# Attention projection by column halves, earlier router, later small transfers and warm-up on zeros in a two-block transformer kernel

## What was changed

- The three small transfers for the relative bias are issued by GpSimd after the first half of the first weight piece has landed, six more after its second half; the constants go one piece later.
- TensorE runs five matmuls on zeros before the first product.
- The second token tile's output projection runs all pairs for columns 0 to 511, then all pairs for the rest, with a signal after each; VectorE adds the residual and takes the statistics of each half on its own.
- ScalarE evicts both transposed halves of the first tile, where VectorE had one; one `repeat` matmul stands after the first logits instead of two, none after the second instead of two.
- The top-four choice is made for each tile on its own, the first ahead of the second tile's logits. The rank product waits for the second tile only in its last matmul.
- Places are formed by one operation instead of two, and the gates are multiplied and summed after the first selection.
- In every one-column Newton step, two multiplications become one operation. This helper serves all the layer and RMS norms.

```diff
...
@@ -66,7 +65,7 @@
     put("flip", np.eye(P)[::-1])
     put("before", p[:, None] < p[None, :])
     put("ones", 1.0)
-    put("slot", p[None, :] % CAP)
+    put("slot", p[None, :] % CAP + 0.5)
     put("expert", np.arange(N_EXP)[None, :])
     put("item", np.arange(EXTRA)[None, :])
     put("item64", CAP * np.arange(EXTRA)[None, :])
@@ -403,7 +402,7 @@
                 sp.dma_start(a_place(0)[:, part], a_w_in[0, :, part]).then_inc(attn_w[0] if j else first_in, 16)
             for p in range(1, 8):
                 sp.dma_start(a_place(p), a_w_in[p, :, :]).then_inc(attn_w[p % 8], 16)
-                if p == 1:
+                if p == 2:
                     sp.dma_start(cst[:, :], consts[:, :]).then_inc(rest_in, 16)
             sp.wait_ge(xT_lo, 2)
             sp.dma_start(x_tok, x.rearrange("(t p) d -> p t d", p=P)).then_inc(x_in, 16)
@@ -432,7 +431,7 @@
             for g in range(2):
                 sp.wait_ge(lo_ready, OUT1 + 2 * g + 2)
                 load_piece(A_OUT[g])
-            sp.wait_ge(out_ps, NT)
+            sp.wait_ge(out_ps, NT + 1)
             load_piece(SPLIT_X)
             for n in range(SPLIT_FIRST, SPLIT_LAST + 1):
                 load_piece(n)
@@ -484,10 +483,13 @@
 
         @block.gpsimd
         def _(pool):
+            pool.memset(at(2048, 512), 0.0).then_inc(zeros_ready, 1)
+            pool.wait_ge(first_in, 16)
             pool.dma_start(bucket_sb, buckets[:, :]).then_inc(rel_in, 16)
             pool.dma_start(behind_sb, behind[:, :]).then_inc(rel_in, 16)
             pool.dma_start(relb_sb, rel_bias[:, :]).then_inc(rel_in, 16)
 
+            pool.wait_ge(attn_w[0], 16)
             fc = ffn_conv.rearrange("j (f p) -> (j f) p", p=P)
             pool.dma_start(vrow_a[:, :], fc[0:P, :]).then_inc(vrow_in, 16)
             pool.dma_start(vrow_b[0:4, :], fc[P:132, :]).then_inc(vrow_in, 16)
@@ -564,6 +566,13 @@
                     yield last
 
 
+            def repeat(b, n, a=None, v=None):
+
+                for _ in range(n):
+                    mm(bank[b][:, :], ident if a is None else a, cst[:, 0:512] if v is None else v, start=True, stop=True)
+
+            pe.wait_ge(zeros_ready, 1)
+            repeat(0, 5, at(2048, P), at(2048, 512))
             pe.wait_ge(xT_hi, 1)
             pe.wait_ge(xT_lo, 1)
 
@@ -639,13 +648,13 @@
                         pe.wait_ge(proj_act, 2 * j)
                         values(j - 1)
 
-            def out_part(q, t):
+            def out_part(q, t, halves=(0, 1)):
 
                 pe.wait_ge(lo_ready, OUT1 + q + 1)
                 for h in (2 * q, 2 * q + 1):
                     hi, lo = (like(v, OUT1 + q)[:, h % 2, :] for v in (w_hi, w_lo))
                     a_hi, a_lo = (v[:, h, t * P:(t + 1) * P] for v in (o_hi, o_lo))
-                    for g in range(2):
+                    for g in halves:
                         cols = slice(g * 512, (g + 1) * 512)
                         for k, (a, w) in enumerate(((a_hi, hi), (a_hi, lo), (a_lo, hi))):
                             last = mm(bank[OUT_BANKS[2 * g + t]][:, :], a, w[:, cols], start=h == 0 and k == 0,
@@ -665,16 +674,12 @@
             out_part(3, 0).then_inc(out_ps, 1)
             pe.wait_ge(proj_act, 2 * PAIRS)
             pe.wait_ge(exp_ready, H)
-            for q in range(PAIRS - 1):
-                out_part(q, 1)
-            out_part(PAIRS - 1, 1).then_inc(out_ps, 1)
-
-            def repeat(b, n):
-
-                for _ in range(n):
-                    mm(bank[b][:, :], ident, cst[:, 0:512], start=True, stop=True)
-
-
+            for g in range(2):
+                for q in range(PAIRS):
+                    last = out_part(q, 1, (g,))
+                last.then_inc(out_ps, 1)
+
+            before = const("before")
             for t in range(NT):
                 pe.wait_ge(h1_ready, t + 1)
                 for g in range(2):
@@ -682,20 +687,22 @@
                     for j in range(4):
                         last = turn(bank[b][:, j * P:(j + 1) * P], h1[:, t, (4 * g + j) * P:(4 * g + j + 1) * P])
                     last.then_inc(h1T_ps, 1)
-                pe.wait_ge(h1T_act, t + 1)
-                pe.wait_ge(h1T_dve, t + 1)
+                if t:
+                    pe.wait_ge(h1T_dve, 1)
+                pe.wait_ge(h1T_act, 2 + t)
                 if t == 0:
                     pe.wait_ge(moe_small_in, 5 * 16)
                 for c in range(KC):
                     last = mm(bank[1 + t][:, 0:N_EXP], h1T[:, c, t * P:(t + 1) * P], wr[:, c, :],
                               start=c == 0, stop=c == KC - 1)
                 last.then_inc(logit_ps, 1)
-                repeat(3, 2)
+                if t == 0:
+                    repeat(3, 1)
 
             pe.wait_ge(chosen_ready, 1)
-            before = const("before")
             mm(bank[0][:, 0:N_EXP], before, chosen[:, 0, :], start=True, stop=True)
             mm(bank[0][:, N_EXP:2 * N_EXP], ones, chosen[:, 0, :], start=True, stop=False)
+            pe.wait_ge(chosen_ready, 2)
             mm(bank[0][:, N_EXP:2 * N_EXP], before, chosen[:, 1, :], start=False, stop=True).then_inc(rank_ps, 1)
 
             def gather():
@@ -1120,15 +1127,15 @@
             take_values(PAIRS - 1)
             rough_root(0)
 
-            for b in (4, 6):
+            for b in (4, 5, 6):
                 act.wait_ge(h1T_ps, b - 3)
-                copy(h1T[:, 0:4, (b // 2 - 2) * P:(b // 2 - 1) * P],
+                copy(h1T[:, 4 * (b % 2):4 * (b % 2) + 4, (b // 2 - 2) * P:(b // 2 - 1) * P],
                      bank[b][:, :].rearrange("p (c n) -> p c n", c=4)).then_inc(h1T_act, 1)
-                if b == 4:
+                if b == 5:
                     rough_root(1)
 
-            act.wait_ge(top_ready, 1)
             for t in range(NT):
+                act.wait_ge(top_ready, t + 1)
                 last = activate(gates[:, t, :], logit[:, t, :], ACT.Exp, bias=gate_s[:, t:t + 1])
             last.then_inc(gexp_ready, 1)
 
@@ -1353,9 +1360,9 @@
                 chunks = slice(j * KC // 2, (j + 1) * KC // 2)
                 tt(x_lo[:, chunks, :], x_feat[:, chunks, :], x_hi[:, chunks, :].bitcast(f32), ALU.subtract).then_inc(xT_lo, 1)
                 split_first(j)
+            split_lo(IN1 + 1)
             dve.wait_ge(rel_ps, 1)
             tt(rel_tab, bank[7][0:H, :], behind_sb, ALU.add).then_inc(rel_ready, 1)
-            split_lo(IN1 + 1)
             split_lo(IN1 + 2)
             dve.wait_ge(vcol_ps, 1)
             dve.tensor_copy(vcol[:, :], bank[7][:, 0:164]).then_inc(vcol_ready, 1)
@@ -1410,8 +1417,11 @@
                 c, k = roots[n]
                 v, y, w = (a[:, c:c + k] for a in (variance, inv_root, newton))
                 dve.wait_ge(rough_ready, n + 1)
-                link(tt(w, y, y, ALU.mult))
-                link(tt(w, w, v, ALU.mult))
+                if k == 1:
+                    link(stt(w, y, v, y, ALU.mult, ALU.mult))
+                else:
+                    link(tt(w, y, y, ALU.mult))
+                    link(tt(w, w, v, ALU.mult))
                 link(ts(w, w, -0.5, 1.5, ALU.mult, ALU.add))
                 link(tt(y, y, w, ALU.mult))
                 return y
@@ -1422,50 +1432,38 @@
 
             dve.wait_ge(ln0_in, 32)
             dve.wait_ge(x_in, 16)
+            def choose(t):
+
+                dve.wait_ge(logit_ps, t + 1)
+                link(tt(logit[:, t, :], bank[1 + t][:, 0:N_EXP], br, ALU.add))
+                link(dve.max(top8[:, t, :], logit[:, t, :]))
+                ts(gate_s[:, t:t + 1], top8[:, t, 0:1], -1.0, None, ALU.mult).then_inc(top_ready, 1)
+                link(dve.max_index(top_i[:, t, :], top8[:, t, :], logit[:, t, :]))
+                link(dve.tensor_copy(top_f[:, t, :], top_i[:, t, :]))
+                experts = const("expert").rearrange("p (a e) -> p a e", a=1).to_broadcast([P, TOPK, N_EXP])
+                link(tt(hit[:, t * TOPK:(t + 1) * TOPK, :], experts,
+                        top_f[:, t, 0:TOPK].rearrange("p (k a) -> p k a", a=1).to_broadcast([P, TOPK, N_EXP]),
+                        ALU.is_equal))
+                dve.tensor_reduce(chosen[:, t, :], hit[:, t * TOPK:(t + 1) * TOPK, :].rearrange("p k e -> p e k"), AX.X,
+                                  ALU.add).then_inc(chosen_ready, 1)
+
             for t in range(NT):
-                dve.wait_ge(out_ps, t + 1)
                 for g in range(2):
+                    dve.wait_ge(out_ps, 1 + t * (1 + g))
                     cols = slice(g * 512, (g + 1) * 512)
-                    last = stt(h1[:, t, cols], x_tok[:, t, cols], ALPHA, bank[OUT_BANKS[2 * g + t]][:, :], ALU.mult, ALU.add)
-                link(last)
-                for g in range(2):
-                    last = dve.bn_stats(stats[:, t, g, :], h1[:, t, g * 512:(g + 1) * 512])
+                    link(stt(h1[:, t, cols], x_tok[:, t, cols], ALPHA, bank[OUT_BANKS[2 * g + t]][:, :], ALU.mult, ALU.add))
+                    last = dve.bn_stats(stats[:, t, g, :], h1[:, t, cols])
                 link(last)
```

(44 more changed lines are left out.)

## What the kernel has to compute

```python
t = moba_attention(h, a_w_in[j], a_w_out[j], rel_bias)          # 8 heads, relative bias
h = layer_norm(DEEPNORM_ALPHA * h + t, ln_g[i, 0], ln_b[i, 0])
f = moe_ffn(h, moe_w_router[i], moe_b_router[i], moe_w_gate_up[i], moe_b_gate_up[i],
            moe_w_down[i], moe_b_down[i])                       # 32 experts, top 4, width 1024
h = layer_norm(DEEPNORM_ALPHA * h + f, ln_g[i, 1], ln_b[i, 1])
# second block
h = rmsnorm(x, pre_mix_g[l])
z = jnp.einsum('btd,dc->btc', h, w_in[l])
...
x = x + rmsnorm(mix, post_mix_g[l])
h = rmsnorm(x, pre_ffn_g[l])
u = causal_dwconv(jnp.einsum('btd,df->btf', h, ffn_w_up[l]), ffn_conv_w[l])
...
x = x + rmsnorm(y, post_ffn_g[l])
```

## Where the time went without the edit

| what | value |
|---|---|
| median of 3 runs | 1445.15 us (1445.11 to 1446.24) |
| profiled execution: its own time, its span | 1446.88 us, 1445.1 us |
| TensorE matmuls busy | 1359.8 us (94%) |
| VectorE, ScalarE busy | 438.7 us (30%), 331.5 us (23%) |
| chain of waits: TensorE, DMA, VectorE | 79%, 11%, 6% |
| DMA, mean over the span | 334 GB/s, 483.12 MB |
| DMA, 200 to 300 us | 430 to 433 GB/s |
| mean granted clock | 0.983 |

### Profiler output for the unedited kernel

How to read it: one execution, slowest core, us unless ns; L and a number is a source line. 1 busy time by engine, 2 the same in 40 slices (tenths; PEclk the granted TensorE clock), 3 DMA queues, 4 the chain that set the end, 5 groups by cost and what they waited for, 6 DMA issues and landing times.

```text
span 1445.1 us, 16969 instructions
## 1 busy us (share of the span) xinstructions
PE 1359.8 (94%) x7356; PEld 727.0 (50%) x7356; DVE 438.7 (30%) x727; ACT 331.5 (23%) x532; POOL 57.6 (4%) x72
## 2 busy tenths in 40 slices
PE   7998999999879999999999999999989878999997
PEld 6996333333223333333333333332349874799975
DVE  4555111001010010010010001100157563677754
ACT  4440101101011011011011000110145421565543
POOL 1001000000000000000000000000000000033310
PEclk9998999999979999999999999999999999999999
DMA  9747899999999999999999999999965400654530
GB/s 376 274 185 289 364 431 430 430 431 430 430 416 430 431 429 431 431 430 431 430 431 430 430 430 431 430 431 431 429 254 204 146 30 0 247 191 176 177 115 30
DMA packets 43738, 483.12 MB, mean 334 GB/s; under 512 B 4652, under 2 KB 4704, under 8 KB 13072
## 3 DMA queue, kind: packets, MB, share of 16 engines
q1 hardware_dynamic: 41824, 476.58, 79.3%
q0 software_dynamic: 1840, 5.44, 1.1%
HBM read 480.94 MB, written 1.06 MB: 334 GB/s over the span
## 4 chain that ended last, share of the span: by engine, by line
PE 79%; DMA 11%; DVE 6%; issue 2%; ACT 2%; SPq 0%; ACTq 0%; DVEq 0%
PE bank L732 25%; PE bank L562 18%; PE bank L740 14%; DMA ring<-in_moe_w_gate_up 10%; PE bank L998 4%; PE bank L752 3%; PE bank L705 3%; PE bank L544 3%; PE bank L724 2%; PE bank L957 2%; PE bank L651 2%; PE bank L918 1%; ACT w_hi L1047 1%; DMA ring<-in_a_w_in 1%; DVE ring L1658 1%
## 5 line engine op out<-in xcount | busy, mean ns | idle before, releaser
L732 PE MATMUL bank<-ring,arena 128*64 128x512 f32 x2048 | 451.9, 597 | 14.1 <-DMA ring<-in_moe_w_gate_up 14.1
L732 PEld LDWEIGHTS bank<-ring,arena 128*64 128x64 f32 x2048 | 143.2, 137 | 321.4 <-issue 291.1
L740 PE MATMUL bank<-ring,arena 128*64 128x512 f32 x1024 | 226.8, 595 | 0.9 <-ACT arena L1149 0.9
L1532 DVE TENSOR_SCALAR arena<-bank 128x512 f32<-128x512 f32 x32 | 22.1, 692 | 669.5 <-PE bank L732 669.5
L562 PE MATMUL bank<-x_hi,w_hi 128*128 128x256 f32 x640 | 185.3, 289 | 13.6 <-DVE w_lo L1348 10.4
L562 PE MATMUL bank<-x_lo,w_hi 128*128 128x256 f32 x640 | 183.0, 286 | 0.0
L562 PE MATMUL bank<-x_hi,w_lo 128*128 128x256 f32 x640 | 182.8, 286 | 0.0
L1334 DVE TENSOR_TENSOR w_lo<-ring,w_hi 128x2048 fp32r<-128x2048 f32 x61 | 139.6, 2291 | 115.0 <-ACT w_hi L1047 115.0
L1047 ACT CAST w_hi<-ring 128x2048 fp32r<-128x2048 f32 x61 | 116.4, 1908 | 117.7 <-PE bank L562 92.9
L740 PEld LDWEIGHTS bank<-ring,arena 128*64 128x64 f32 x1024 | 70.7, 137 | 135.7 <-issue 127.9
L1143 ACT ACTIVATE arena<-arena 128x512 f32<-128x512 f32 x32 | 20.2, 630 | 502.7 <-DVE arena L1532 502.7
(11 more groups left out here) (267 smaller groups left out, 1140.2 us busy)
## 6 DMA issues: line engine op xcount, KB each, us to landing
ring<-in_moe_w_gate_up SPq DMA_DIRECT2D x128, 2048.0 KB, 25.5
ring<-in_moe_w_down SPq DMA_DIRECT2D x64, 2048.0 KB, 27.3
ring<-in_ffn_w_up SPq DMA_DIRECT2D x22, 1024.0 KB, 4.8
ring<-in_w_in SPq DMA_DIRECT2D x14, 1024.0 KB, 6.5
ring<-in_a_w_in SPq DMA_DIRECT2D x11, 1024.0 KB, 19.0
ring<-in_ffn_w_down SPq DMA_DIRECT2D x11, 1024.0 KB, 4.9
ring<-in_a_w_out SPq DMA_DIRECT2D x2, 2048.0 KB, 20.7
ring<-in_w_out SPq DMA_DIRECT2D x2, 2048.0 KB, 8.1
```

Of the source, the lines that this page charges most:

```text
L732: last = mm(bank[q // 2][half * 64:half * 64 + 64, :], chunk(xeT, c), w[:, c % 2, q * 512:(q + 1) * 512], start=False, stop=c == KC - 1)
L740: last = mm(bank[3][half * 64:half * 64 + 64, :], chunk(actT, c), w[:, c % 4, half * 512:(half + 1) * 512], start=c == 0, stop=c == KC - 1)
```

## A guess before measuring

From the ring's first refill to the last expert, weight transfers at about 430 GB/s were taken to set the pace. Gains of 5.0 + 1.3 + 1.5 = 7.8 us gave 1437.3 us, range 1433.8 to 1441.0 us (8 in 10).

## Timing with the edit

New time over old: 0.997, so close to no change.

| | before | changed |
|---|---|---|
| median of 20 runs each | 1445.72 us | 1441.26 us (1435.54 to 1444.98) |
| ratio, 95% interval | | 0.997 (0.9962 to 0.9979) |
| span of the profiled execution | 1445.1 us | 1441.8 us |
| output projection ends | 124.4 us | 124.8 us |
| first expert's weight products start | 148.4 us | 144.9 us |

The kernel is 4.5 us faster by the medians, 3.0 to 5.5 us by the interval; 7.8 us had been forecast. The two profiled executions differ by 3.3 us; that of the changed kernel took 1443.59 us, 2.3 us more than the median.

What follows compares the result with a forecast made beforehand.

Steps and rivals of the forecast that it cites:

- the hole: Weight stream between 148 and 156 us, 5.4 us lost: an earlier first expert closes it, gaining 5.0 us.
- the start: Kernel start: zeros warm TensorE, but the relative-bias product waits for late transfers, which eats most; 1.3 us gained.
- the Newton steps: After the experts: each one-column step about 0.19 us shorter, some eight times on the path; 1.5 us gained.
- 6 to 7 us less: Router part up to the first expert: summed saving from residual, repeats, first-tile choice and two small operations; closes the hole.
- its way to the other side: Bias product stands 6 us or more, clock drops around the router, hole stays: about 1450 us; slower by over 0.2%: 0.03.
- the warm start: First 12 matmuls, 2.78 us at the low clock: zeros should warm TensorE; part of the 1.3 us start term.

## Afterwards

### Why the prediction was partly right

**Where the time came from: right, and shown.** The prediction said that the experts' stage runs at the pace of the weight stream, and that time is won there only by closing the stream's hole between 148 and 156 us or by starting the stream earlier. The main cause of the 4.5 us is that hole: the first expert starts 20.1 us after the output projection has ended instead of 24.0, frees its first ring slot earlier, and the hole shrinks from 5.4 us of missing bytes to 1.6 us; the last expert ends 3.6 us earlier. Four more unread matmuls of 0.86 us, put before the first expert, moved the last expert's end from 1057.3 to 1059.1 us, though that execution's projection had ended 1.6 us earlier; put before expert 3 they did not delay it: it ended at 1055.7 us. Counted from the first expert's start, the end came after 912.4 us in the first case and 912.2 us in the second, as in the changed kernel (912.4). With the time of the missing bytes between 144 and 156 us, at 430 GB/s, taken off, the distance from the projection's end to the last expert's end is 930.6 to 931.1 us in seven of the eight profiles (one of each kernel: the one before, the changed one and the six made from it) (936.4 - 5.4 = 931.0 us, changed 932.5 - 1.6 = 930.9 us); in the eighth, without the zeros, it is 932.1 us, which stays open. With the changed kernel's start put back as it was, the router part kept its 20.0 us; which of its several edits brought how much of the 3.9 us was not tried. The stream moves 430 GB/s while it runs. The Trainium skill (DMA: Bandwidth & Descriptors, Where 436 GB/s comes from) puts the fabric's ceiling at 435 GB/s; the trace agrees, so by that ceiling there was hardly a faster stream to be had, only less standing. The same section lets the HBM side bind at about 358 GB/s in transfers from HBM to SBUF; with one core running, the measured 430 GB/s lies above that, and the measurement decides.

**The step that failed: the size of each term, above all because the sum left TensorE's clock out.** The sum was 5.0 us for the hole, 1.3 us for the start and 1.5 us for the Newton steps, 7.8 us in all. Measured in the two profiles they are 3.9 us, -0.4 us and 0.5 to 1.1 us, and the time came out 0.3 us above the range of 1433.8 to 1441.0. That it came out so near the range's end says little: the kernel before was itself 0.6 us above the 1445.15 us from which the prediction had counted.

- *The hole, 5.0 us forecast, 3.9 measured.* The prediction counted 6 to 7 us less from the projection to the first expert and got 3.9. The missing 2 to 3 us went to TensorE's clock: it fell to the low level at about 132 us and was back only at about 143 us, and the engine had been busy for 5.6 of the 8 us ahead of the fall, with no idle stretch over 1.2 us. The second tile's logits took 3.08 us for 1.94, and the first gather 3.68 us for 1.94, both in the chain of waits, 2.9 us together. The kernel before had the low clock there too (0.58 and 0.57 from 128 to 136 us), but there it lay in good part on the two unread matmuls between the tiles, which took 3.57 us in the very row that the prediction used, against 0.86 us each at the high clock. So the rows of the kernel before already had a cost that the sum left out: with fewer such matmuls and a shorter path, the low stretch came to lie on logits and gather. With them put back as before, two after each tile's logits, the clock fell again (0.59 from 132 to 136 us), but onto them; the gather took 1.94 us, the distance was 18.4 us, 5.6 us less than before and still short of the 6 to 7, and the hole was all but gone. Its ratio of 0.9968 against the changed kernel's 0.997 shows no gain in time. In the six profiles with only one such matmul the gather took 3.32 to 3.68 us and the distance was 18.6 to 21.0 us, so the clock's timing varies by itself as well. The prediction had a lower clock only in its way to the other side, where the hole stayed whole, and none in its sum.

- *The start, 1.3 us forecast, -0.4 measured in the changed kernel's profile, and 1.2 in others.* The prediction saw that the bias product would wait for its late table, but let the rest of the warm start through. The table's transfer, 1 KB, was issued at 9.0 us and landed at 15.2, so the bias product began at 15.2 us; without the zeros it began at 15.0 us, and with the small transfers early at 15.1, as they then held up the weights. Against 16.3 us before that is a gain of 1 us, and in the changed kernel's profile the clock took it back: TensorE ran out of work at 14 us, waited 1.06 us, and had the low clock from 16.6 to 20 us, 1.5 us on the 48 matmuls. Of four profiles with this start two show the fall (7.43 us for the 48 matmuls) and end the projection at 124.8 and 124.9 us; two do not (5.95 us) and end it at 123.2 us, 1.2 us earlier than the 124.4 us before. So the size of 1.3 us came out in the two profiles in which the clock held, and the sum had no term for a fall. That the size came out there is in part luck, for the zeros, which the prediction credited with it, are not needed: without them, and with the small transfers late, the projection ended at 123.1 us; with the zeros and the small transfers early, at 123.1 us as well. Either part alone gave the whole gain. In the four profiles with another start, the kernel before among them, the 48 matmuls took 5.95 to 6.10 us. With the whole start put back as before, the kernel took 1441.27 us, ratio 0.9973, no different from the changed kernel's 0.997.

- *The Newton steps, 1.5 us forecast.* From the last expert to the second block's first product the path is 0.5 us shorter, as it is in all seven profiles with the shorter step. Behind that product another 0.6 us went, but this is not shown to be the steps' doing: over that same stretch the seven profiles with the shorter step took 304.7 to 308.6 us, the kernel before 308.2. The one operation that replaces two takes 0.21 us where each had 0.15 or so, so a step saves about 0.13 us rather than 0.19; eight of them would be 1.0 us, an estimate from those rows.

**Not foreseen.** The product after the experts took 59.28 us in place of 57.87 in the changed kernel's profile, since it began with a stretch at the low clock (0.72 from 1073 to 1077 us, 0.85 from 1077 to 1081); in the kernel before the low stretch (0.71 and 0.86 from 1069 to 1077 us) had ended when the product began. It is 57.9 us in four of the six profiles of the kernels made from the changed one and 59.3 us in two, so it does not always come with the change; with one profile of the kernel before, whether it also happens there is not known. The Trainium skill (TensorE: Matmul & The Clock Gate, Part 1: The HAM clock gate) says of the number of matmuls at the low clock at a kernel's start that it is "run-variable" for one and the same kernel. The trace agrees that the clock differs between executions: the same start code gave 5.95 and 7.43 us.

### What to carry to other kernels

When a stage runs at the pace of a stream, look for where the stream stands and ask what frees its first slot: work moved ahead of that moment counts in full, work behind it, on an engine that has slack there, not at all, and a cheap pair of runs (the same small delay before and behind it) shows which is which. Price a shorter serial part at both clock levels when it leaves TensorE with idle stretches, for a stretch at the low clock that had lain on filler can then lie on work, and cost part of what the shorter path gained. Before warming an engine for an early product, find the product in that stretch that waits for a transfer: the time won ahead of it turns into waiting. And read a term of a few us in more than one profile: here the same start code ended a stage at 123.2 or 124.8 us.

### What the runs showed of the hardware

The clock fell without any long idle stretch. In the changed kernel's start the longest idle stretches of TensorE were 1.6 us (before its first product), 0.9 and 1.06 us. The windows of the changed kernel (us; busy us of PE, PEld, DVE, ACT and POOL; granted clock, DMA share, GB/s) come first, and then those of a kernel with the same start whose clock did not fall (it has two unread matmuls after each tile's logits, much later):

```profile
14.00:16.00 2.00, 0.94 (x4) 0.09 (x2) 1.45 (x1) 0.83 (x2) 0.00 (x0) 1.00 1.03 412
16.00:18.00 2.00, 2.00 (x11) 1.81 (x11) 1.81 (x3) 1.58 (x1) 0.28 (x1) 0.67 1.01 417
18.00:20.00 2.00, 2.00 (x11) 2.00 (x11) 1.91 (x1) 0.00 (x0) 0.22 (x1) 0.50 1.04 438
```

```profile
14.00:16.00 2.00, 1.00 (x3) 0.09 (x2) 1.57 (x1) 0.84 (x2) 0.00 (x0) 1.00 1.02 409
16.00:18.00 2.00, 2.00 (x17) 1.96 (x17) 1.81 (x3) 1.46 (x1) 0.40 (x1) 1.00 1.03 428
18.00:20.00 2.00, 2.00 (x19) 2.00 (x19) 1.79 (x1) 0.78 (x2) 0.10 (x1) 1.00 1.02 430
```

Busy time in 14 to 16 us differs by 0.06 us between the two, and from 18 to 20 us the clock differs by a factor of two. And a transfer of 1 KB on GpSimd's queue took 6.2 us from issue to landing while all transfers together, the weights on the other queue above all, moved 400 GB/s.
